# A hand-placed slot table for the attention half steps, per-block norms at both ends, and a held-back load: one decoder layer on eight cores

## The chip, the cores and the metric

The kernel runs on the 8 cores of one Trainium2 chip. Every core runs the same program on its own 4096 of the 4 x 8192 tokens, plus a halo of 128 tokens ahead of them; nothing is exchanged between cores. The metric is the device time of the slowest core in microseconds (us).

A core has a matmul engine (PE; its weight loads are listed as PEld), a vector engine (DVE), a scalar engine (ACT), GpSimd (POOL) and a queue engine (SP) that here only issues DMAs. Each engine runs its own instructions strictly in order and waits on semaphores for the others.

## What is computed

```python
def rms_norm(x, gain):
    xf = x.astype(jnp.float32)
    y = xf * lax.rsqrt(jnp.mean(xf * xf, axis=-1, keepdims=True) + RMS_EPS)
    return (y * gain.astype(jnp.float32)).astype(x.dtype)

def swiglu(u, w_in, w_out):
    gate, up = jnp.split(u @ w_in, 2, axis=-1)
    return (jax.nn.silu(gate) * up) @ w_out

# one layer, D_MODEL 1024, D_FF 2816, 8 query heads of 64 with 2 key heads, window 128
h = h + 0.5 * swiglu(rms_norm(h, g_ffn1), w_ffn1_in, w_ffn1_out)
u = rms_norm(h, g_mix); q, k, v, gate_b, gate_c, xc = split(u @ w_mix_in)
attn = sliding_window_attention(rope(q), rope(k), v, sinks)      # blocks of 128
conv = gate_b * causal_conv3(gate_c * xc)
h = h + concat(rms_norm(attn), rms_norm(conv)) @ w_mix_out
h = h + cross_attention(rms_norm(h, g_xattn), rms_norm(mem, g_mem))   # 256 memory tokens
h = h + 0.5 * swiglu(rms_norm(h, g_ffn2), w_ffn2_in, w_ffn2_out)
return rms_norm(h, g_final)
```

## The kernel before

The work is written as one long list of slots. The backbone is the two feed-forward blocks: 8 **jobs** (`JOBS`), four for the first block (f1) and four for the second (f2), each for 1024 tokens. A job has 120 **units** on PE, one in each slot: 88 of gate (`g`) and up (`u`) projections, 8 matmuls of 512 columns each, and 32 output units (`o`), 11 matmuls each. Gate units are followed by a tanh on ACT (L997) and two products on DVE (L1191, L1199); output units only by a residual add on DVE (L1206). Their results go through three of the eight PSUM banks in turn, so PE can run at most three units ahead of DVE.

Everything else is hung into these slots as **steps**. The attention, convolution and cross-attention work goes by **half** (`H` 0 to 7, 512 tokens): `plan_half` puts the steps of a half at distances from the half's base slot, and the bases lie 90 slots apart (`HSTEP`). Half 0 starts in job 1, half 7 in job 6. `plan` builds the lists, and every engine walks over the same slots: PE does a slot's steps and then its unit; ACT and DVE first finish the unit of the slot before, then do their share of the steps. So a step's place in the list sets its order on each engine, and an engine that waits in a step holds up everything behind it. Nothing else sets the order: no scheduler, no priorities.

The steps that matter here, by the names in the code:

- A norm is a chain over four engines: `sq` (ACT, sum of squares of a block of 128 tokens, L1018 or L1012), `newton` (POOL, mean and power, L1568 and L1572, one for a pair of blocks), `xn` (DVE, scaling, L1219), `T` (PE, eight 128x128 transposes, L725, then a copy of the bank to `uF` or `uM`, L1031). `("FN", j, q)` is the norm of job j's input, four pairs q of blocks; `("N1", H, q)` that before attention, `("N2", H, q)` that before cross-attention, `("FIN", j, q)` the final norm, which ends in `fin` (DVE, L1228) and `store`.
- The scaled blocks lie in two buffers (`xn`), given out in the order in which PE transposes. A third `xn` waits until PE has transposed the first of them.
- Attention, per group i of 0 to 7: `S` (PE, scores), its maximum (DVE), `P` (ACT, exponentials), `R` (DVE, L1352 to L1359), `AT` (PE, transposes, L866), `tri` (DVE), `V` (PE). Convolution, per c of 0 to 3: `xc`, `gc`, `gb` (PE, 8 matmuls each), taps and `y` (DVE, ACT), `ssC` (PE, its sum of squares). `newtonM` is the root of the half's two norms ahead of the output projection `mo`, whose DVE part (L1410) needs it.
- `T`, `AT`, `xc`, `gc`, `gb` and the first part of `mo` take turns on two PSUM banks, so each of them waits until the one two before it has been emptied.
- POOL issues the DMAs of weight tiles between its `newton` steps, in one queue. A tile whose ring slot still holds a weight that is being written back as bf16 waits for that write (`kept`), and what stands behind it on POOL waits too.
- SP issues `hF` (the 1024-token residual block), `xload`, `hM`, stores and write-backs, also in one queue.

At the start SP loads the eight blocks of `hF`, the gain `gF` and the rest in one go, and the first norms, one `newton` for each pair, go ahead of the first unit (slots 1 to 11; job 0 starts at slot 6). At the end the four pairs of `("FIN", 7, q)` stand behind the last output unit.

## Time and profile before

| | us |
|---|---|
| median of 3 runs | 3046.5 |
| their lowest and highest | 2731.29, 3233.29 |
| the profiled execution, device time | 2725.69 |
| its span on the slowest core (core 6) | 2724.1 |
| spans of all eight cores | 2712.5 to 2724.1 |
| PE busy in that span | 2622.3 (96%) |
| DVE, ACT, POOL busy | 1550.8, 874.0, 357.6 |

The timed runs lie far apart; the rows below describe the profiled execution alone, in which all eight cores had a granted TensorE clock of 0.995 to 0.997. PE is busy for 96% of the span, so the question to the profile is where the other 102 us are, and what ends each of those waits.

### The profile page before, as it was taken

The numbers are of one execution on the slowest core, as the hardware profiler recorded it, in microseconds if no ns is written. First come the engines' busy times: TensorE is split into PE (matmuls) and PEld (weight loads), VectorE is DVE, ScalarE is ACT, GpSimd is POOL, SyncE is SP. The second block draws the span as 40 slices with busy tenths as digits, with TensorE's granted clock in tenths as the row PEclk, the third lists the DMA queues.
The fourth block names the chain that finished last, engine by engine and source line by source line (L and its number), as shares of the span: only waits on it lengthen the run. The fifth ranks groups of instructions, "written<-read, shape, count | busy, mean of one in ns | idle before, by whom it ended". The sixth has DMA issues, their size and how long they took to land.

```text
span 2724.1 us, 45487 instructions; the slowest of 8 cores (2712.5 to 2724.1 us)
## 1 busy us (share of the span) xinstructions
PE 2622.3 (96%) x15043; PEld 1357.7 (50%) x15326; DVE 1550.8 (57%) x2942; ACT 874.0 (32%) x1996; POOL 357.6 (13%) x677
## 2 busy tenths in 40 slices
PE   6999999999999999999999999999999999999997
PEld 3544444554455445544554455446544654464443
DVE  4543567547754765466548655675476656645334
ACT  3213433234331334222434232433243432343011
POOL 2100201111111111101111111111111111101000
PEclk9999999999999999999999999999999999999999
DMA  9787999353455238867664435435424472324422
GB/s 195 126 192 182 209 253 278 107 176 129 160 176 176 93 113 224 221 180 171 173 207 170 129 132 176 165 120 171 171 94 138 147 253 85 131 83 147 151 84 83
DMA packets 127012, 434.01 MB, mean 159 GB/s; under 512 B 15040, under 2 KB 20800, under 8 KB 126784
## 3 DMA queue, kind: packets, MB, share of 16 engines
q0 software_dynamic: 64960, 235.14, 32.9%
q1 hardware_dynamic: 61824, 195.93, 21.1%
q8 instruction: 130, 2.13, 0.3%
q14 instruction: 98, 0.80, 0.1%
...
## 4 chain that ended last, share of the span: by engine, by line
PE 88%; DVE 4%; DMA 3%; issue 3%; ACT 1%; POOL 1%; DVEq 0%; SPq 0%; ACTq 0%; POOLq 0%
PE ps L682 83%; PE ps L725 2%; DVE xn L1219 1%; DMA xst<-x 1%; DMA k_in<-wt 1%; DMA vo<-stage 1%; DVE hF L1228 1%; PE ps L840 1%; DMA hF<-x 1%; PE ps L877 1%; PE ps L854 1%; ACT junk L1018 1%; PE ps L866 0%; POOL sm L1572 0%; PE ps L768 0%
## 5 line engine op out<-in xcount | busy, mean ns | idle before, releaser
L682 PE MATMUL ps<-uF,wt 128*128 128x512 bf16 x5482 | 1266.7, 380 | 13.7 <-DVE sg L1191 4.5
L682 PEld LDWEIGHTS ps<-uF,wt 128*128 128x128 bf16 x5632 | 546.3, 98 | 637.3 <-issue 22.0
L682 PE MATMUL ps<-wt,act 128*128 128x512 bf16 x2739 | 626.0, 379 | 4.7 <-DVE sg L1191 0.7
L997 ACT ACTIVATE sg<-ps 128x512 f32<-128x512 f32 (+1 forms) x374 | 216.3, 578 | 891.2 <-PE ps L682 778.4
L682 PEld LDWEIGHTS ps<-wt,act 128*128 128x128 bf16 x2816 | 273.0, 98 | 318.3 <-issue 4.4
L1191 DVE SCALAR_TENSOR_TENSOR sg<-sg,ps 128x512 f32<-128x512 f32 (+1 forms) x374 | 246.7, 660 | 248.4 <-ACT sg L997 247.2
L1206 DVE SCALAR_TENSOR_TENSOR hF<-ps,hF 128x512 f32<-128x512 f32 x256 | 176.6, 690 | 319.1 <-PE ps L682 302.3
L1199 DVE TENSOR_TENSOR act<-sg,ps 128x512 bf16<-128x512 f32 x352 | 241.9, 687 | 126.0 <-PE ps L682 103.6
L682 PE MATMUL ps<-uM,wt 128*128 128x512 bf16 x1050 | 251.7, 379 | 7.3 <-issue 2.7
L682 PE MATMUL ps<-wt,mixT 128*128 128x256 bf16 (+1 forms) x1522 | 241.8, 308 | 8.8 <-ACT uF L1031 7.2
L682 PEld LDWEIGHTS ps<-wt,mixT 128*128 128x128 bf16 x1536 | 147.3, 98 | 81.6 <-issue 13.7
L682 PEld LDWEIGHTS ps<-uM,wt 128*128 128x128 bf16 x1088 | 101.1, 98 | 128.4 <-issue 15.7
L1582 POOL DMA_DIRECT2D wt<-k_in x121 | 65.4, 542 | 582.1 <-PE ps L682 366.1
L682 PE MATMUL ps<-wt,uM 128*128 128x256 bf16 (+1 forms) x1280 | 137.8, 262 | 0.0
L1410 DVE SCALAR_TENSOR_TENSOR hM<-ps,mx,hM 128x512 f32<-128x512 f32 x128 | 94.2, 748 | 71.0 <-PE ps L682 42.4
L1031 ACT COPY uF<-ps 128x1024 bf16<-128x1024 bf16 x60 | 60.6, 1011 | 211.9 <-PE ps L725 211.8
L725 PE MATMUL ps<-cbf,xn 128*128 128x128 bf16 x1056 | 82.3, 222 | 44.1 <-DVE xn L1219 39.8
L682 PEld LDWEIGHTS ps<-wt,uM 128*128 128x128 bf16 x1280 | 113.6, 98 | 18.8
L725 PEld LDWEIGHTS ps<-cbf,xn 128*128 128x128 bf16 x1056 | 70.1, 99 | 77.9 <-issue 54.3
L1080 ACT ACTIVATE pfour<-ps,soft 128x128 f32<-128x128 f32 x256 | 90.6, 369 | 53.5 <-DVE soft L1338 53.5
L1018 ACT ACTIVATE junk<-hM 128x1024 bf16<-128x1024 f32 x64 | 67.5, 1055 | 120.3 <-DMA hM<-h 63.7
L1318 DVE TENSOR_REDUCE soft<-ps 128x2 f32<-128x512 f32 x64 | 44.2, 691 | 102.5 <-PE ps L682 102.4
...
## 6 DMA issues: line engine op xcount, KB each, us to landing
...
```

Source lines behind the costliest of these rows:

```text
L682: m = e.matmul(out, lhsT=a, rhs=b, start=i == 0, stop=i == len(pairs) - 1)
L725: m = e.transpose(psb(b)[:, kc * 128:(kc + 1) * 128], t[:, kc * 128:(kc + 1) * 128], identb)
L997: e.activation(out=t[:, 0:n], in_=ps[:, B.of(unit), 0:n], func=AF.Tanh, scale=0.5).then_inc(*act_gate.tick(("sg", unit)))
L1018: e.activation(out=junk[:, :], in_=src, func=AF.Square, accum_out=t[:, 0, i:i + 1]).then_inc(*act_norm.tick(("ss", nk, i), ("junk", junk_n ...
L1031: e.copy(out=dst, in_=psb(B.of(key)).rearrange("p (k c) -> p k c", k=KC)).then_inc(*act_out.tick(("free", key), *names))
L1080: m = e.activation(out=pf4[f][:, n, :], in_=ps[:, B.of(key), h2 * 256 + 128:h2 * 256 + 256], func=AF.Exp, bias=soft[i][:, 0, n:n + 1], acc ...
L1191: e.scalar_tensor_tensor(out=t[:, 0:n], in0=t[:, 0:n], scalar=1.0, in1=ps[:, B.of(gate), 0:n], op0=ALU.add, op1=ALU.mult).then_inc(*dve_ff ...
L1199: e.tensor_tensor(out=dst, in0=t[:, 0:n], in1=up, op=ALU.mult).then_inc(*dve_ffn.tick(("free", unit), ("sgread", gate), ("act", j, c, s)))
L1206: e.scalar_tensor_tensor(out=dst, in0=ps[:, B.of(unit), :], scalar=0.25, in1=dst, op0=ALU.mult, op1=ALU.add).then_inc(*dve_ffn.tick(("free ...
L1318: e.tensor_reduce(out=t[:, 0, 0:2], in_=ps[:, B.of(key), :].rearrange("p (h n) -> p h n", h=2), axis=AX.X, op=ALU.max, negate=True).then_i ...
L1410: e.scalar_tensor_tensor(out=hb, in0=ps[:, B.of(key), :], scalar=mx[2 * (H % 2) + part][:, 2, blk:blk + 1], in1=hb, op0=ALU.mult, op1=ALU. ...
L1582: e.dma_start(out=t[:, :, :], in_=tile_src(key).rearrange("p (k n) -> p k n", n=t.shape[2])).then_inc(*landed.tick(("tile", key)))
```

## The change

A table `AT` now holds, for each kind of step of a half, its distance from the half's base, where the code had formulas. A table `JOINT` holds the slots of each job's input norms, with a slot for each of the two `sq` and the two `T` of a pair. The first norms and the last ones get one root for each block instead of one for a pair (`by_block`). The last norm's steps stand between the last output units. SP waits for block 2 of `hF` before it issues blocks 4 and on. The number of matmuls and of all DVE and ACT instructions is the same; POOL has 16 more.

```diff
+AT = {
+    "hM": (-14, -12),
+    "N1sq": (-8, -4),
+    "N1xn": (-4, -2),
+    "N1T": (-1, -2, -1, 0),
...
+    "AT": (15, 19, 25, 28, 32, 36, 40, 44),
...
-    norm(("FN", 0, 0), 1, 1, 2, 3)
-    norm(("FN", 0, 1), 2, 2, 4, 5)
-    norm(("FN", 0, 2), 6, 6, 7, 8)
-    norm(("FN", 0, 3), 8, 8, 9, 10)
+    for q, (sq, scaled, transposed) in enumerate(((1, 2, 3), (2, 4, 5), (6, 7, 8), (8, 9, 10))):
+        for i in range(2):
+            put(sq, "sq", ("FN", 0, q), i)
+            put(sq, "newton", ("FN", 0, q), i)
+            put(scaled, "xn", ("FN", 0, q), i)
+            put(transposed, "T", ("FN", 0, q), i)
...
-    for q in range(4):
-        for i in range(2):
-            put(b + 1 + q, "sq", ("FIN", 7, q), i)
-        put(b + 1 + q, "newton", ("FIN", 7, q))
-        for i in range(2):
-            put(b + 2 + q, "fin", ("FIN", 7, q), i)
-            put(b + 2 + q, "store", 7, 2 * q + i)
+    for blk in range(8):
+        q, i = blk // 2, blk % 2
+        put(b - 7 + blk, "sq", ("FIN", 7, q), i)
+        put(b - 7 + blk, "newton", ("FIN", 7, q), i)
+        put(b - 6 + blk, "fin", ("FIN", 7, q), i)
+        put(b - 6 + blk, "store", 7, blk)
...
+    def by_block(nk):
+        return nk[0] == "FN" and nk[1] == 0 or nk[0] == "FIN" and nk[1] == 7
...
+            if b == 4:
+                for s in seen.need(("hF", 0, 2)):
+                    e.wait_ge(*s)
```

What moves in a half, in slots from its base (before, now): `sq` and `newton` of N1's first pair from -6 to -8; the first block's `T` from -3 to -1, behind the second block's at -2; `S`, `P`, `R`, `AT`, `tri` of groups 0 and 1 one slot earlier; `AT` 2 one later; `gb` 1 one earlier, `gb` 2 one later, `gb` 3 with its `ssC` and the convolution's `newtonM` two earlier; `tri` 7 and `XS` 1 and 5 one earlier, `XS` 6 one later; two `mo` of the second part by one slot. Of the joint norms, job 3's input has its third pair's `xn` one slot earlier and three `sq` moved by one or two, job 4's one `T` one later and one pair's `xn` one earlier, job 6's one `T` two later and one a slot earlier; the others stay.

**The norm ahead of half 3 (slots 420 to 424).** Here job 3 (the first f2 job) is in its gate and up units. PE before; `L725` is a `T`, `uF,wt_316` a unit, `uM,wt_317` the key projection that starts the half:

```order
L725 MATMUL ps<-cbf,xn_51 128x128 x8
L682 MATMUL ps<-uF,wt_316 128x512 x8
L725 MATMUL ps<-cbf,xn_52 128x128 x8
L682 MATMUL ps<-uF,wt_316 128x512 x8
L725 MATMUL ps<-cbf,xn_51 128x128 x8
L682 MATMUL ps<-uF,wt_316 128x512 x8
L725 MATMUL ps<-cbf,xn_52 128x128 x8
L682 MATMUL ps<-uF,wt_316 128x512 x8
L682 MATMUL ps<-uM,wt_317 128x512 x8
```

PE now, from the same unit on:

```order
L719 MATMUL ps<-uF,wt_316 128x512 x8
L762 MATMUL ps<-cbf,xn_51 128x128 x8
L719 MATMUL ps<-uF,wt_316 128x512 x8
L762 MATMUL ps<-cbf,xn_52 128x128 x8
L762 MATMUL ps<-cbf,xn_51 128x128 x8
L719 MATMUL ps<-uF,wt_316 128x512 x8
L762 MATMUL ps<-cbf,xn_52 128x128 x8
L719 MATMUL ps<-uF,wt_316 128x512 x8
L719 MATMUL ps<-uM,wt_317 128x512 x8
```

The first transposes stand one unit later, and the pair's first block is transposed behind its second (here `xn_52` holds the first block). POOL at the same place before; `sm_99` and `sm_100` are the roots of N1's two pairs, `wt_324` the load that waits for a write-back:

```order
L1582 DMA wt_322<-w_ffn_in 128x2048
L1582 DMA wt_323<-k_cx 128x2048
L1582 DMA wt_324<-w_ffn_out 128x2048
L1568 TENSOR_SCALAR sm_99<-sm_99 128x2
L1572 TENSOR_TENSOR sm_99<-sm_99,mhalf 128x2
L1568 TENSOR_SCALAR sm_100<-sm_100 128x2
L1572 TENSOR_TENSOR sm_100<-sm_100,mhalf 128x2
```

POOL now:

```order
L1619 DMA wt_322<-w_ffn_in 128x2048
L1605 TENSOR_SCALAR sm_99<-sm_99 128x2
L1609 TENSOR_TENSOR sm_99<-sm_99,mhalf 128x2
L1619 DMA wt_323<-k_cx 128x2048
L1619 DMA wt_324<-w_ffn_out 128x2048
L1605 TENSOR_SCALAR sm_100<-sm_100 128x2
L1609 TENSOR_TENSOR sm_100<-sm_100,mhalf 128x2
```

The first pair's root now stands ahead of two loads, the second pair's is where it was.

**The seam of jobs 5 and 6 (slots 736 and 737, half 6).** PE before; `xn_51` and `xn_52` are the first pair of job 6's input, `ones,sqc_77` is `ssC` 3, `wt_485,mixT` the units of `mo`, `wt_486` to `wt_488` an output unit, `cbf,pbfour` `AT` 7:

```order
L725 MATMUL ps<-cbf,xn_51 128x128 x8
L889 MATMUL ps<-ones,sqc_77 128x1 x4
L682 MATMUL ps<-wt_485,mixT 128x512 x8
L682 MATMUL ps<-wt_486,act 128x512 x4
L682 MATMUL ps<-wt_487,act 128x512 x4
L682 MATMUL ps<-wt_488,act 128x512 x3
L725 MATMUL ps<-cbf,xn_52 128x128 x8
L866 MATMUL ps<-cbf,pbfour 128x128 x4
L682 MATMUL ps<-wt_485,mixT 128x512 x4
```

PE now:

```order
L926 MATMUL ps<-ones,sqc_77 128x1 x4
L719 MATMUL ps<-uF,wt_484 128x512 x16
L719 MATMUL ps<-wt_485,mixT 128x512 x8
L719 MATMUL ps<-wt_486,act 128x512 x4
L719 MATMUL ps<-wt_487,act 128x512 x4
L719 MATMUL ps<-wt_488,act 128x512 x3
L762 MATMUL ps<-cbf,xn_51 128x128 x8
L903 MATMUL ps<-cbf,pbfour 128x128 x4
L719 MATMUL ps<-wt_485,mixT 128x512 x4
```

`ssC` 3 stands two units earlier, and no transpose is left between it and `mo`. At the seam of jobs 2 and 3 `ssC` 3 moves in the same way, but the transpose stays.

**The end on DVE.** The last rows before; `hF<-ps,hF` is an output unit's residual add, `hF<-hF,sm,gF` a `fin`:

```order
L1206 SCALAR_TENSOR_TENSOR hF<-ps,hF 128x512 x16
L1228 SCALAR_TENSOR_TENSOR hF<-hF,sm_99,gF 128x1024 x2
L1228 SCALAR_TENSOR_TENSOR hF<-hF,sm_100,gF 128x1024 x2
L1228 SCALAR_TENSOR_TENSOR hF<-hF,sm_101,gF 128x1024 x2
L1228 SCALAR_TENSOR_TENSOR hF<-hF,sm_102,gF 128x1024 x2
```

And now, the last eight of them:

```order
L1265 SCALAR_TENSOR_TENSOR hF<-hF,sm_100,gF 128x1024
L1243 SCALAR_TENSOR_TENSOR hF<-ps,hF 128x512
L1265 SCALAR_TENSOR_TENSOR hF<-hF,sm_101,gF 128x1024
L1243 SCALAR_TENSOR_TENSOR hF<-ps,hF 128x512
L1265 SCALAR_TENSOR_TENSOR hF<-hF,sm_101,gF 128x1024
L1243 SCALAR_TENSOR_TENSOR hF<-ps,hF 128x512
L1265 SCALAR_TENSOR_TENSOR hF<-hF,sm_102,gF 128x1024 x2
```

Six of the eight `fin` now stand between residual adds, and two behind the last one.

## Rows read from the trace of the kernel before

**Rows 1.** The page: the span, and each engine's busy time

```profile
span 2724.1 us, 45487 instructions; the slowest of 8 cores (2712.5 to 2724.1 us)
...
PE 2622.3 (96%) x15043; PEld 1357.7 (50%) x15326; DVE 1550.8 (57%) x2942; ACT 874.0 (32%) x1996; POOL 357.6 (13%) x677
```

**Rows 2.** PE's waits: waited for, us in total, times, longest

```profile
PE ps L725 <- DVE xn L1219: 39.8, 16, 13.8
```

**Rows 3.** Timeline of PE, start: start us, us, work, [idle before <-releaser]

```profile
23.45 1.01 PE L725 MATMUL ps<-cbf,xn 128*128 128x128 bf16 x8 [7.52 <-DVE xn L1219]
...
26.60 6.33 PE L682 MATMUL ps<-uF,wt 128*128 128x512 bf16 x16 [0.94 <-DVE uF L1429]
...
39.53 0.61 PE L725 MATMUL ps<-cbf,xn 128*128 128x128 bf16 x8 [2.25 <-DVE xn L1219]
```

**Rows 4.** Timeline, start: SP's loads, ACT's square, POOL's root, DVE's scaling

```profile
2.44 3.85 SPq L1622 DMA_DIRECT2D hF<-x  x6
...
19.55 1.06 ACT L1018 ACTIVATE junk<-hF 128x1024 bf16<-128x1024 f32 x1 [3.11 <-DMA hF<-x]
...
21.20 0.72 POOL L1572 TENSOR_TENSOR sm<-sm,mhalf 128x2 f32<-128x2 f32 x1
...
22.02 2.48 DVE L1219 SCALAR_TENSOR_TENSOR xn<-hF,sm,gF 128x1024 bf16<-128x1024 f32 x2 [5.29 <-POOL sm L1572]
```

**Rows 5.** Timeline of PE at the norms ahead of halves 1, 3 and 5

```profile
595.18 0.61 PE L725 MATMUL ps<-cbf,xn 128*128 128x128 bf16 x8 [0.89 <-DVE xn L1219]
...
1137.59 1.01 PE L725 MATMUL ps<-cbf,xn 128*128 128x128 bf16 x8 [5.28 <-DVE xn L1219]
1138.40 3.41 PE L682 MATMUL ps<-uF,wt 128*128 128x512 bf16 x8
...
1142.09 1.89 PE L682 MATMUL ps<-uF,wt 128*128 128x512 bf16 x7
...
1668.71 0.61 PE L725 MATMUL ps<-cbf,xn 128*128 128x128 bf16 x8 [0.61 <-DVE xn L1219]
```

**Rows 6.** Timeline of POOL at the norm ahead of half 3

```profile
1134.39 0.53 POOL L1582 DMA_DIRECT2D wt<-w_ffn_out  x1 [14.24 <-ACT junk L1018]
...
1135.33 0.71 POOL L1572 TENSOR_TENSOR sm<-sm,mhalf 128x2 f32<-128x2 f32 x1
```

**Rows 7.** Timeline of PE and DVE, seams of jobs 2 and 3, 5 and 6

```profile
991.31 1.02 PE L682 MATMUL ps<-wt,mixT 128*128 128x512 bf16 x4 [1.46 <-ACT uF L1031]
...
994.98 1.41 DVE L1410 SCALAR_TENSOR_TENSOR hM<-ps,mx,hM 128x512 f32<-128x512 f32 x2 [4.90 <-POOL mx L1572]
...
996.07 0.61 PE L725 MATMUL ps<-cbf,xn 128*128 128x128 bf16 x8 [1.36 <-DVE hM L1410]
...
1030.42 0.61 PE L725 MATMUL ps<-cbf,xn 128*128 128x128 bf16 x8 [0.88 <-DVE hM L1410]
...
2103.37 1.89 PE L682 MATMUL ps<-wt,mixT 128*128 128x512 bf16 x8 [1.25 <-ACT uF L1031]
```

**Rows 8.** Timeline of PE in halves 1, 2 and 4

```profile
650.28 1.67 PE L682 MATMUL ps<-uM,wt 128*128 128x512 bf16 x7 [0.92 <-ACT uF L1031]
...
980.72 0.38 PE L866 MATMUL ps<-cbf,pbfour 128*128 128x128 bf16 x4 [0.78 <-DVE pbfour L1359]
...
1471.74 0.38 PE L866 MATMUL ps<-cbf,pbfour 128*128 128x128 bf16 x4 [0.37 <-DVE pbfour L1359]
```

**Rows 9.** Timeline at the end, DVE, ACT, POOL and SP

```profile
2708.28 0.69 POOL L1572 TENSOR_TENSOR sm<-sm,mhalf 128x2 f32<-128x2 f32 x1
...
2710.79 9.65 DVE L1228 SCALAR_TENSOR_TENSOR hF<-hF,sm,gF 128x1024 f32<-128x1024 f32 x8
2711.30 1.06 ACT L1012 ACTIVATE xjunk<-hF 128x1024 bf16<-128x1024 f32 x1 [1.45 <-DVE hF L1206]
2712.15 8.70 SPq L1636 DMA_DIRECT2D out<-hF  x8
...
2713.46 1.55 POOL L1572 TENSOR_TENSOR sm<-sm,mhalf 128x2 f32<-128x2 f32 x1
```

More of the change, by code:

```diff
@@ L156 @@
 HSTEP = 90
+AT = {
[11 rows of a table added]
+    "tri": (16, 20, 25, 29, 33, 37, 41, 44),
+    "V": (22, 30, 38, 46),
+    "ssA": (24, 32, 40, 48),
+    "xc": (12, 20, 28, 36),
+    "gc": (13, 21, 29, 37),
+    "gb": (16, 23, 33, 38),
+    "y": (17, 24, 34, 39),
+    "ssC": (19, 26, 37, 41),
[12 rows of a table added]
+}
+JOINT = (
[7 rows of a table added]
+)
 AHEAD = 20
@@ L272, in plan @@
             put(b + 60, "gF", ("FN", j + 1))
-            first = [(-36, -28, -25, -18), (-24, -19, -17, -16), (-16, -13, -11, -10), (-11, -8, -6, -5)]
-            mid = [(-34, -26, -23, -16), (-22, -17, -14, -13), (-13, -10, -8, -7), (-7, -2, 1, 2)]
-            last = [(-34, -26, -23, -16), (-22, -17, -14, -13), (-13, -10, -8, -7), (-13, -6, -4, -3)]
-            for q, (load, sq, scaled, transposed) in enumerate(first if j == 0 else last if j == 6 else mid):
+            for q, (load, sq0, sq1, scaled, t0, t1) in enumerate(JOINT[j]):
                 nk = ("FN", j + 1, q)
@@ L280, in plan @@
                         put(end + load, "xload", nk, i)
-                    put(end + sq + i, "sq", nk, i)
+                    put(end + (sq0, sq1)[i], "sq", nk, i)
                     put(end + scaled, "xn", nk, i)
-                    put(end + transposed + i, "T", nk, i)
-                put(end + sq + 1, "newton", nk)
+                    put(end + (t0, t1)[i], "T", nk, i)
+                put(end + sq1, "newton", nk)
     b1 = base[1]
@@ L318, in plan_half @@
     for b in range(4):
-        put(1 if H == 0 else -14 + 2 * (b // 2), "hM", H, b)
+        put(1 if H == 0 else AT["hM"][b // 2], "hM", H, b)
     if H:
         for q in range(2):
+            sq, xn = AT["N1sq"][q], AT["N1xn"][q]
             for i in range(2):
-                put(2 * q - 6, "sq", ("N1", H, q), i)
-            put(2 * q - 6, "newton", ("N1", H, q))
-            for i in range(2):
-                put(2 * q - 4, "xn", ("N1", H, q), i)
-                put(2 * q - 3 + i, "T", ("N1", H, q), i)
+                put(sq, "sq", ("N1", H, q), i)
+                put(xn, "xn", ("N1", H, q), i)
+                put(AT["N1T"][2 * q + i], "T", ("N1", H, q), i)
+            put(sq, "newton", ("N1", H, q))
     else:
@@ L346, in plan_half @@
         if i % 2:
[L347 to L348 removed]
+            put(AT["V"][i // 2], "V", H, i // 2)
+            put(AT["ssA"][i // 2], "ssA", H, i // 2)
     for c in range(4):
         if H == 0:
[L351 to L357 removed]
@@ L358, in plan_half @@
-    put(49, "newtonM", H, 0)
+            put(AT["xc"][c], "zhalo", H, c)
+        for name in ("xc", "gc", "gb", "y", "ssC"):
+            put(AT[name][c], name, H, c)
+    put(max(AT["ssC"]), "newtonM", H, 1)
+    put(max(AT["ssA"]) + 1, "newtonM", H, 0)
     for m in range(8):
-        put(43 + m * 3 // 4, "mo", H, 1, m // 4, m % 4)
-        put(49 + m * 3 // 4, "mo", H, 0, m % 2, m // 2)
-    put(43, "gM", (H, "xat"))
+        put(AT["mo1"][m], "mo", H, 1, m // 4, m % 4)
+        put(AT["mo0"][m], "mo", H, 0, m % 2, m // 2)
@@ L363, in plan_half @@
+    put(AT["gM"][0], "gM", (H, "xat"))
     if H < 7:
-        put(44, "cs", H + 1)
+        put(AT["gM"][0] + 1, "cs", H + 1)
     for q in range(2):
+        sq, xn = AT["N2sq"][q], AT["N2xn"][q]
         for i in range(2):
-            put(53 + 2 * q, "sq", ("N2", H, q), i)
-        put(53 + 2 * q, "newton", ("N2", H, q))
-        for i in range(2):
-            put(55 + 2 * q, "xn", ("N2", H, q), i)
-            put(57 + 2 * q + i, "T", ("N2", H, q), i)
+            put(sq, "sq", ("N2", H, q), i)
+            put(xn, "xn", ("N2", H, q), i)
+            put(AT["N2T"][2 * q + i], "T", ("N2", H, q), i)
+        put(sq, "newton", ("N2", H, q))
@@ L622, in dve_copies, with n_root @@
         return nk[0] == "FN" and nk[1] == 0 and i == 1
+    def by_block(nk):
+        return nk[0] == "FN" and nk[1] == 0 or nk[0] == "FIN" and nk[1] == 7
+    def n_root(nk, i):
+        return ("root", nk, i) if by_block(nk) else ("root", nk)
     def n_width(nk):
@@ L1216, in scale @@
             t = xn[r_xn.of((nk, i))]
-            for s in seen.need(*ready, landed, ("root", nk), ("xnread", *prev) if prev is not None else None):
+            for s in seen.need(*ready, landed, n_root(nk, i), ("xnread", *prev) if prev is not None else None):
                 e.wait_ge(*s)
@@ L1225, in final @@
             g, landed = n_gain(nk)
-            for s in seen.need(landed, ("root", nk), ("ss", nk, i)):
+            for s in seen.need(landed, n_root(nk, i), ("ss", nk, i)):
                 e.wait_ge(*s)
```

51 lines of the change are left out of this document (19 added, 32 removed), and 25 rows, old and new, of tables (AT, JOINT).

## The prediction, made before the changed kernel was run

> **What bounds the kernel now.** First the page: PE is busy for 96% of the span [rows 1], so only PE's own idle time, and the work before its first and after its last matmul, can be won. Then PE's waits: the largest group by far is transposes that wait for a scaled block, 39.8 us in 16 waits [rows 2]. Then the timeline of PE, gap by gap. Up to the first unit at 26.60 PE does nothing but 32 transposes [rows 3]; behind its last matmul some 14 us pass, in which DVE runs eight final scalings in a row [rows 9]; in between lie some forty gaps of 0.3 to 5.3 us, each where a hand-placed step stands one or two slots too early for what it needs [rows 5, 7, 8]. The other engines' busy time is not the measure: DVE is idle for 43% of the span, yet it ends most of these gaps, because it runs strictly in the order of the list.
>
> The sum is made against the profiled execution: 2725.7 us, span 2724.1. That is 5.6 below the lowest of the timed runs and 321 below their median; I forecast for executions like the profiled one.
>
> **The end.** Before, DVE starts the eight `fin` at 2710.79, after the last residual add, and needs 9.65 us; SP issues the last store at the end of its row, 2712.15 + 8.70 = 2720.85 [rows 9]. Now seven of the eight can be done before block 7 asks. Per block, from the end of its residual add, which for block 7 is 2710.8, since DVE goes on to its first `fin` at once: 0.5 to the square (2710.79 to 2711.30), 1.06 and about 0.2 for its read-out, 0.4 for mean and hand-over as between load and power in [rows 6] (1134.39 + 0.53 to 1135.33), power 0.69 [rows 9], hand-over 0.1, scaling 1.28. That is 4.2 in all, against 2.4 from one block to the next; while block b's root runs, DVE adds block b+1 and scales b-1. So block 7's scaling ends at 2715.0, its store is issued at 2715.1, and with the row's last 0.33 us SP is done at 2715.4. **Gain 2720.85 - 2715.4 = 5.4.** PE is not held: DVE's share of a block is 0.69 + 1.28 = 1.97 of 2.4 us. One thing could spoil this: the power on POOL took 0.69 us beside residual adds but 1.55 beside `fin` [rows 9]. Block 7's root should start at 2712.6, when `fin` of block 6 (2.4 us ahead in every step, so 2711.3 to 2712.6) is just over. If they do meet, that costs up to 1.3: gain 4.1.
>
> The Trainium skill (SBUF — State Buffer, "Who interferes with whom") says that a DVE instruction with two SBUF inputs and a GpSimd one that reads SBUF exclude each other for a whole instruction. With it the end's sum is 4.1 if the two meet and 5.4 if not; the longer row above agrees in kind.
>
> **The start.** Before, the pair's root waits for both blocks. Block 3 has landed when ACT starts on it at 19.55; root at 21.20, two scalings at 22.02 of 2.48 together [rows 4], then transposes, copy, first unit at 26.60 [rows 3]. Now block 2, which ACT squared 4 us earlier, is scaled before block 3's root is out, and only one scaling of 1.24 stands on the path: **1.3**. The same happens to the fourth pair, where PE waited 2.25 [rows 3]: its first block's root comes 1.25 us earlier (one square and its read-out), so **1.2**. SP holds back blocks 4 to 7 until block 2 has landed; before, all six from block 2 on were issued within 3.85 us of 2.44 [rows 4], so that blocks 4 to 7 shared the queue with 3. If block 3 lands earlier, all of that is won, up to 3.5 us (then block 1's work and the gain's landing bind); I take **0.5**, because nothing in the trace shows how much they shared. The cost side: block 4 is issued 11 us later than before and is wanted at about 23; two to three us of wait would be the price. Start: 3.0, between -1 and 6.
>
> The Trainium skill (DMA: Bandwidth & Descriptors, "Queues, rings and completion order") has each DMA engine take descriptors in ring order, by which later blocks can't delay block 3: start 2.5 by it, 3.0 by mine.
>
> **The norm ahead of a half.** The first `T` moves one unit later on PE (1.89 us for 8 matmuls) [rows 5]. At halves 1 and 5 that swallows 0.89 and 0.61 [rows 5]: **1.5**. At half 3 the wait is 5.28 us. It is POOL's: the root came at 1135.33, behind a load that had sat until 1134.39 [rows 6]. It now stands ahead of that load, so the first pair is done some 7 us earlier. Late next is the second pair's root, still behind the load; it came 0.9 us after the first. PE then has unit 420, a `T`, unit 421 and a `T` behind it before it asks for that pair, 4.4 us of work; the scaled block is there at about 1137.5, as before. So of 5.28 about 1.2 stay: **4.1**. After the gap the transposes took 1.01 us instead of 0.61 and the next 8 matmuls 3.41 instead of 1.89 [rows 5]: 427 ns for 512 columns, the lower of the clock's two levels (1.2 against 2.4 GHz), after PE had been idle for 5 us. Behind gaps of up to 1.4 us no such row stands [rows 7], so this goes too: **1.9**. At half 7 the second pair waits for a landing; nothing is won. The price of the swap: DVE, in slot -2, now waits for a transpose one unit later, about one unit or 2 us in each of seven halves, with residual products behind it; PE has two banks of lead (3.8 us), so I count 0, and 2 x 7 = 14 if the lead were used up. The two `sq` that stand two slots earlier wait for a landing if it is late; POOL and ACT would carry that on.
>
> **The seams, jobs 2/3 and 5/6.** DVE sat 4.90 us in `mo` for `newtonM`, since `ssC` 3 was just ahead; PE then waited 1.36 for the bank [rows 7]. `ssC` 3 and the root now stand two slots (3.5 us) earlier and off this path. The wait of 1.46 for ACT's copy [rows 7] came from a square that itself waited for `ssC` 3: about 0.5 of it stays at the first seam, none at the second, where the transpose has gone. (1.36 + 0.96) + (1.36 + 1.46) = **5.1**.
>
> **Attention and convolution steps.** Half 1's `gb` 0 waited 0.92 for a copy; `AT` 0 now stands between. `AT` 6 of half 2 waited 0.78; `gb` 3 is now ahead of it [rows 8]. Halves 5 and 6 repeat this: 2 x 1.7 = **3.4**. Job 3's third pair waits 0.88, job 6's `mo` 1.25 for a transpose's copy [rows 7]; both steps move apart: **2.1**. Against this, `AT` 1 stands one unit (1.73 + overhead) earlier, while DVE's work ahead of its `R` stays. Where DVE is full, in half 4 beside four pairs of `fin`, it waited 0.37 already [rows 8] and will wait about 3.7 where the four gaps ahead and behind it made 3.1: **-0.6**. In the other halves it had 1.6 to 2.3 us in hand, so nothing to 0.2. Small gaps that I haven't counted on either side I set against each other.
>
> Middle: 1.5 + 4.1 + 1.9 + 5.1 + 3.4 + 2.1 - 0.6 = 17.5. **Sum: 5.4 + 3.0 + 17.5 = 25.9, so 2725.7 - 25.9 = 2700 us.** Bounds: 2693 with every end good, and executions differ by some 3 us more, so 2690; 2712 with the end at 4.1, the start at 0.5 and half of the middle.
>
> **Rivals.**
> A. *The gaps only move.* Shifts of one slot pay at the step they serve and open a gap at the next one, as in half 4. Then only the two ends count: 2725.7 - 5.4 - 3.0 = 2717. For it: three bank turns couple all these steps. Against it: the two largest terms of the middle (half 3, the seams) remove a cause, not a distance. 0.17.
> B. *The held-back load bites.* Blocks 4 to 7 land late and the pairs 2 and 3 wait instead, 2.5 us net loss at the start: 2700 + 5.5 = 2706. 0.08, inside the range.
> C. *Slower than before:* `AT` 1 one unit early makes a wait in every half, not in half 4 alone. It decides from 25.9 / 8 = 3.2 us in each half; at the 3.7 us of half 4 it costs 29.6 in all, against which 25.9 stand: 2729. Against it speaks the 1.6 us or more in hand elsewhere. 0.03.
>
> The forecast itself, 2690 to 2712, has 0.70, and 0.02 is left for anything else. The range 2690 to 2720 takes in A and B. 2% is 55 us, and about what a measurement of this kernel can tell from no change; no case reaches it. Faster by more 0.01, within 0.98, slower by more 0.01.
>
> **What the changed profile would show.** End: `fin` rows of 1.28 apart by 2.4, and the last matmul 9 us before the end instead of 14. Start: first unit near 24.8, `newton` rows in twos, the wait at the fourth pair near 1. Half 3: a gap near 1.2 at its third transpose, and no unit of 3.41. Seams: DVE's wait for `mx` gone. Half 4: one gap above 2 at `AT` 1. What would make it wrong: gaps above 2 us at new places, above all ahead of `T` at slot -1 or in units behind it (the swap), or a first unit later than 26.

## The result and the profile after

The changed kernel takes 2697.93 us (median of 8 runs, 2695.51 to 2702.04); the kernel before 2731.13 (median of 8). The ratio of the two is **0.9884, with a 95% interval of 0.9872 to 0.9897**: 0.0116 x 2731 = 31.7 us less, within 2%. Three of the eight runs of the kernel before (3020 to 3233 us) were in a slower state, in which the cores of one die show a lower granted clock, so every ratio and mean span here compares the other runs alone. The profiled executions give 2725.7 and 2695.65, so 30.0 less. Forecast were 2700 and a gain of 25.9.

First the page of the changed kernel, its slowest core, beside [rows 1]; then its waits, beside [rows 2].

```profile
span 2694.1 us, 45777 instructions; the slowest of 8 cores (2685.9 to 2694.1 us)
...
PE 2635.5 (98%) x15326; PEld 1357.4 (50%) x15326; DVE 1554.0 (58%) x2942; ACT 874.7 (32%) x1996; POOL 367.0 (14%) x693
```

PE's share rises from 96% to 98%. Gaps of 0.25 us and more in front of a matmul sum to 69.3 us before (core 6) and to 48.9 after (core 4). The rest of the 30 us lies behind the last matmul, in smaller gaps, and in matmuls that no longer run at the lower clock.

Timeline at the end (PE, DVE, SP), beside [rows 9], columns as in [rows 3]:

```profile
2679.82 4.91 PE L719 MATMUL ps<-wt,act 128*128 128x512 bf16 x22
2679.92 9.83 SPq L1676 DMA_DIRECT2D out<-hF  x5
...
2687.32 0.55 POOL L1609 TENSOR_TENSOR sm<-sm,mhalf 128x1 f32<-128x1 f32 x1
...
2688.06 1.28 DVE L1265 SCALAR_TENSOR_TENSOR hF<-hF,sm,gF 128x1024 f32<-128x1024 f32 x1 [1.04 <-POOL sm L1609]
```

PE is done at 2684.73, the last scaling ends at 2689.34, the last store is issued by 2689.75. From the last matmul to there it is 5.0 us, where it was 10.8 (2710.08 to 2720.85), on each of the eight cores.

Start, beside [rows 3, 4]:

```profile
2.44 15.09 SPq L1662 DMA_DIRECT2D hF<-x  x6
...
20.13 1.06 ACT L1055 ACTIVATE junk<-hF 128x1024 bf16<-128x1024 f32 x1 [3.50 <-DMA hF<-x]
...
22.43 1.28 DVE L1256 SCALAR_TENSOR_TENSOR xn<-hF,sm,gF 128x1024 bf16<-128x1024 f32 x1 [3.35 <-POOL sm L1609]
...
25.81 6.15 PE L719 MATMUL ps<-uF,wt 128*128 128x512 bf16 x16 [0.94 <-DVE uF L1466]
...
26.75 1.28 DVE L1256 SCALAR_TENSOR_TENSOR xn<-hF,sm,gF 128x1024 bf16<-128x1024 f32 x1 [1.08 <-POOL sm L1609]
26.99 1.10 POOL L1605 TENSOR_SCALAR sm<-sm 128x1 f32<-128x1 f32 x1 [0.34 <-ACT junk L1055]
```

One scaling stands ahead of the last transposes of the pair now, not two, but block 3 is in later: ACT starts on it at 20.13 instead of 19.55. The last row is new: POOL's mean beside a scaling takes 1.10 us, not 0.19.

Norm ahead of half 3, PE and then POOL, beside [rows 5, 6]:

```profile
1126.13 0.61 PE L762 MATMUL ps<-cbf,xn 128*128 128x128 bf16 x8
1126.58 1.89 PE L719 MATMUL ps<-uF,wt 128*128 128x512 bf16 x8
...
1130.19 0.61 PE L762 MATMUL ps<-cbf,xn 128*128 128x128 bf16 x8 [1.27 <-DVE xn L1256]
```

```profile
1119.47 0.71 POOL L1609 TENSOR_TENSOR sm<-sm,mhalf 128x2 f32<-128x2 f32 x1
...
1126.92 0.54 POOL L1619 DMA_DIRECT2D wt<-w_ffn_out  x1 [6.17 <-DMA k_in<-wt]
...
1127.87 0.72 POOL L1609 TENSOR_TENSOR sm<-sm,mhalf 128x2 f32<-128x2 f32 x1
```

The first pair's root is out at 1120.18, 6.7 us ahead of the held load (1126.92), the second pair's right behind it. Of 5.28 us of wait 1.27 are left, at the third transpose and on this core alone, and the unit behind runs in 1.89. Over the eight cores the wait was 2.7 to 5.4 us before, 4.2 on average.

The seam of jobs 2 and 3, beside [rows 7], and attention block 1 of half 4 with what follows, beside [rows 8]:

```profile
988.31 1.02 PE L719 MATMUL ps<-wt,mixT 128*128 128x512 bf16 x4 [0.39 <-ACT uF L1068]
...
993.40 1.02 PE L719 MATMUL ps<-wt,mixT 128*128 128x512 bf16 x4 [1.02 <-ACT uF L1068]
...
1456.64 0.38 PE L903 MATMUL ps<-cbf,pbfour 128*128 128x128 bf16 x4 [2.70 <-DVE pbfour L1396]
1456.86 0.24 PE L926 MATMUL ps<-ones,sqc 128*128 128x1 bf16 x4
1456.99 2.86 PE L719 MATMUL ps<-uF,wt 128*128 128x512 bf16 x8
```

1.46 became 0.39, the 1.36 behind DVE's wait for `mx` is gone, and 0.91 in front of `mo` is 1.02 now. At half 4 the wait of 2.70 is new, and the eight matmuls behind it take 2.86 instead of 1.89 us.

Spans of single cores differ by up to 12 us within one execution, so the account goes by the mean of the eight cores. For each core and a few units the start in the kernel after is taken from that in the kernel before (one profiled execution each); the difference of two such leads is what the stretch between them won.

| stretch | predicted | measured, us |
|---|---|---|
| start, up to the units behind the fourth pair | 3.0 | 1.8 |
| from there to job 1 | 0 | -2.0 |
| job 1 and half 1, to job 2's last gate units | 1.8 | 1.4 |
| seam of jobs 2 and 3 | 4.0 | 5.7 |
| norm ahead of half 3 | 6.0 | 6.0 |
| rest of half 3, start of job 4 | 0 | 1.4 |
| half 4 | -0.6 | -0.7 |
| half 5 | 1.5 | 2.3 |
| seam of jobs 5 and 6 | 4.9 | 5.3 |
| halves 6 and 7 | 0 | 2.8 |
| behind the last matmul | 5.4 | 5.0 |
| sum, before rounding | 26 | 28.8 |

Each stretch ends at a unit ahead of which both kernels have done the same steps. One unit earlier or later can show up to two us more or less where the table has moved a step across it.

The 28.8 is less than the 31.7 of the ratio in part because the profiled execution of the kernel before was a quick one: the mean span of its cores is 2718.9 us, that of 18 runs beside the first experiments 2722.4.

### The profile page after: what moved, and what is told of

The parts are those of the page before. It is cut to its first block, busy times and chain, and to the rows that moved or that the text cites. A ratio compares the mean times of both kernels' runs of the same rounds, so it can differ in the third digit from the quotient of the medians.

```text
span 2694.1 us, 45777 instructions; the slowest of 8 cores (2685.9 to 2694.1 us)
## 1 busy us (share of the span) xinstructions
PE 2635.5 (98%) x15326; PEld 1357.4 (50%) x15326; DVE 1554.0 (58%) x2942; ACT 874.7 (32%) x1996; POOL 367.0 (14%) x693
## 3 DMA queue, kind: packets, MB, share of 16 engines
q1 hardware_dynamic: 61824, 195.93, 21.7%
## 4 chain that ended last, share of the span: by engine, by line
PE 93%; DMA 3%; DVE 2%; issue 1%; ACT 1%; POOL 0%; SPq 0%; DVEq 0%; POOLq 0%; ACTq 0%
PE ps L719 88%; PE ps L762 2%; PE ps L877 1%; DMA vo<-stage 1%; DMA hF<-x 1%; PE ps L914 1%; DVE xn L1256 1%; DMA xst<-x 1%; PE ps L891 1%; PE ps L903 1%; DMA k_in<-wt 0%; PE ps L805 0%; ACT pfour L1117 0%; DVE hF L1265 0%; DMA h<-hM 0%
## 5 line engine op out<-in xcount | busy, mean ns | idle before, releaser
L719 PE MATMUL ps<-uF,wt 128*128 128x512 bf16 x5632 | 1285.0, 380 | 5.7 <-DVE sg L1228 4.8
L719 PE MATMUL ps<-wt,act 128*128 128x512 bf16 x2816 | 634.8, 380 | 0.5 <-DVE sg L1228 0.5
L719 PE MATMUL ps<-uM,wt 128*128 128x512 bf16 x1088 | 257.7, 380 | 2.8 <-ACT xs L1197 1.0
```

What stands on the lines that cost most here:

```text
L719: m = e.matmul(out, lhsT=a, rhs=b, start=i == 0, stop=i == len(pairs) - 1)
```

## Experiments: the parts one at a time

Every ratio below is against the kernel before, run on the same chip. Since the parts are worth a few us, the mean of the eight cores' spans over the compared runs is given too, with a 95% interval; by it the whole change is worth 31.2 us (2722.4 to 2691.2). These two come from different rounds of runs, the first from the 18 runs of the kernel before beside the first experiments, the second from the nine runs of the changed kernel; a difference between a variant and the changed kernel below is taken across rounds too, and the kernel before alone lay between 2721.4 and 2722.5 in four rounds.

**The new end alone**, block-wise from the residual adds on:

```diff
-    for q in range(4):
-        for i in range(2):
-            put(b + 1 + q, "sq", ("FIN", 7, q), i)
...
+    for blk in range(8):
+        q, i = blk // 2, blk % 2
+        put(b - 7 + blk, "sq", ("FIN", 7, q), i)
...
```

> The kernel before with the new end alone (block-wise roots, scalings and stores of job 7). Theory: in the changed kernel the last store was issued 5.0 us behind the last matmul instead of 10.8, and the eight cores lost 5.0 us on average behind their last matmul, so here the time falls by 5.0 us (4 to 6; ratio 0.998) and the last matmul stands where it stood. Rival: the end's gain belongs to the tables (another order ahead of job 7's last units); then the tail shortens by less than 3 us here or the last matmul comes later.

Measured: 0.9984 (0.9974 to 0.9995), mean span 5.1 ± 1.3 us less. As the theory has it. From the last matmul to the last store's issue it is 5.3 us on each core. One part of the expectation did not show: in the profiled execution the last matmul stands 4.3 us later on average than in the profile before, not where it stood. Some 2 us of that come up to job 1 and 1.3 at half 3, and this kernel touches neither place. There PE waits for a landing, and POOL's held load shows it (its slowest core, half 3):

```profile
1140.59 0.53 POOL L1617 DMA_DIRECT2D wt<-w_ffn_out  x1 [17.57 <-DMA k_in<-wt]
...
1143.79 1.01 PE L760 MATMUL ps<-cbf,xn 128*128 128x128 bf16 x8 [8.61 <-DVE xn L1254]
```

In the four variants that leave this norm alone (new end, new start, joints, attention) the wait is 3.2 to 8.7 us over the cores, 5.0 to 6.2 on average, against 4.2 in the profile before.

**The new start alone**, and **the changed kernel with the old start**; in both the diff is the loop over the four pairs of job 0 and SP's wait:

```diff
-    norm(("FN", 0, 1), 2, 2, 4, 5)
...
+            put(sq, "newton", ("FN", 0, q), i)
...
```

> The kernel before with the new start alone (block-wise roots of job 0, blocks 4 to 7 held back until block 2 has landed). Theory: the lead of the start is lost inside job 0. In the changed kernel the eight cores led by 1.1 us at slot 10 and by -0.3 us at the first unit of job 1, since the wait for the third pair ahead of job 1 ends with a landing that comes at the same time in both kernels. So: first unit 0.5 to 1.5 us earlier, first unit of job 1 within 0.7 us of before on average over the cores, time within 1 us. Rival (the prediction's term): the start's gain of 1 to 3 us lives to the end of the run.

Measured: 0.9990 (0.9979 to 1.0000), mean span 1.8 ± 1.6 us less.

> The changed kernel with the old start (roots by pair, no held-back loads). The start alone gave 1.8 us with an interval of 0.2 to 3.4 (mean over the cores in undisturbed runs). Theory: what the start wins is mostly lost at the landing ahead of job 1, so this is 0 to 1.5 us slower than the changed kernel, that is ratio 0.9884 to 0.9890 to the kernel before. Rival (the prediction's term of 3.0): 3 us slower or more, ratio 0.9895 or above.

Measured: 0.9891 (0.9873 to 0.9910), mean span 28.5 ± 2.5 us less. That is 0.7 in 1000, 1.9 us, behind the whole change, and 2.7 by the mean span; neither is clear of its interval. The profiles say more, since seven of the kernels have the new start and seven the old one. Their averages over the cores (us, with the spread from kernel to kernel):

| | old start | new start |
|---|---|---|
| block 3 landed | 19.5 ± 0.3 | 19.9 ± 0.1 |
| first unit starts | 26.7 ± 0.3 | 25.8 ± 0.1 |
| a tanh of job 0 behind the fourth pair | 63.8 ± 0.3 | 62.1 ± 0.2 |
| first residual add of job 0's second half | 288.4 ± 0.6 | 287.5 ± 0.2 |
| a tanh in job 1 | 354.5 ± 1.1 | 354.0 ± 0.5 |

So the new start is worth 1.7 us in job 0, not 3.0. The last row leaves out two kernels with the new start whose edits act just ahead of it. By that row 0.4 us is left at job 1, with an uncertainty of about 1: my theory that the lead is mostly lost at the landing ahead of job 1 fits, and a lead of 1.4 is not excluded. The timed runs, 1.8 ± 1.6 for the start alone, don't decide either.

**The changed kernel without SP's wait** (blocks 4 to 7 no longer held back):

```diff
-            if b == 4:
-                for s in seen.need(("hF", 0, 2)):
-                    e.wait_ge(*s)
```

> The changed kernel without SP's wait for block 2 ahead of the loads of blocks 4 to 7. In the changed kernel's trace block 3 landed at 19.1 to 20.3 us over the cores against 17.4 to 19.4 before, so holding the later blocks back did not bring it forward. Theory: their issue has no part in block 3's landing, which is set by what was issued ahead of it; without the wait block 3 lands in the same 19 to 20 us, the first unit starts within 0.5 us of 25.6 us (mean of the cores), and the time is within 1 us of the changed kernel (ratio 0.988 to 0.989). Rival (the prediction's 0.5 us, and up to 3.5): block 3 lands 0.5 to 3 us later without the wait and the first unit with it. Rival of the other sign (its price): blocks 4 to 7 land 1 us or more earlier without the wait and the fourth pair's waits of 0.85 and 1.53 us shrink.

Measured: 0.9891 (0.9874 to 0.9909), mean span 30.7 ± 0.7 less. Timeline of this kernel, SP and ACT:

```profile
2.44 3.64 SPq L1662 DMA_DIRECT2D hF<-x  x6
...
20.28 1.06 ACT L1055 ACTIVATE junk<-hF 128x1024 bf16<-128x1024 f32 x1 [4.04 <-DMA hF<-x]
...
25.97 4.21 PE L719 MATMUL ps<-uF,wt 128*128 128x512 bf16 x12 [0.94 <-DVE uF L1466]
```

All six loads are issued within 3.6 us again, and nothing moves: over the cores block 3 lands at 19.9 us on average (19.8 with the wait, 19.0 in the kernel before), block 4 at 21.7 (21.5 with the wait, 21.6 before), whether it was issued at 4 or at 15 us. SP's wait does nothing measurable, for good or bad. That block 3 lands 0.4 us later in all seven kernels with the new start is therefore not its doing; no run shows what is.

**The first pair's squares and root at slot -8 instead of -6, alone**; and **the first pair's transposes at -1, -2 instead of -3, -2, alone**; and **the changed kernel with the old transposes**:

```diff
-    "N1sq": (-6, -4),
+    "N1sq": (-8, -4),
...
-    "N1T": (-3, -2, -1, 0),
+    "N1T": (-1, -2, -1, 0),
```

> The kernel before with the squares and the root of the first pair ahead of a half in slot -8 instead of -6, and nothing else. Theory: of the 6.0 us won at half 3 the wait behind POOL's held load is the cause, and the one-slot swap of transposes on PE only adds cover; so the wait of 5.28 us and the matmuls at the lower clock go here too, 4.5 to 6 us are won at half 3, less than 1 us elsewhere, time 5 us less. Rival: without the swap PE runs into the second pair's wait and into the halves' small waits; then less than 3 us are won at half 3.

Measured: 0.9968 (0.9955 to 0.9980), mean span 7.3 ± 1.8 us less. Of this 5.8 us are won at half 3 (mean of the cores), 1.0 at half 1, 0.8 at half 5. Against the longer waits in the profiles of the new end, the new start, the joints and the attention distances it would be 0.6 to 2.3 us more. PE at half 3 on its slowest core, without a wait and without a slow unit:

```profile
1136.58 0.61 PE L761 MATMUL ps<-cbf,xn 128*128 128x128 bf16 x8
1137.03 1.89 PE L718 MATMUL ps<-uF,wt 128*128 128x512 bf16 x8
1138.76 0.61 PE L761 MATMUL ps<-cbf,xn 128*128 128x128 bf16 x8
1139.20 1.89 PE L718 MATMUL ps<-uF,wt 128*128 128x512 bf16 x8
```

> The kernel before with the first pair's transposes ahead of a half one unit later (slots -1 and -2 for -3 and -2), and nothing else. The prediction put 1.5 us on it (waits of 0.89 and 0.61 us at halves 1 and 5) and 0 on DVE's longer wait. But the squares alone, two slots earlier, already won 1.0 and 0.8 us at halves 1 and 5. Theory now: the swap alone still swallows these two waits, since the transposes ask 1.9 us later, so 1.5 us plus up to 1.9 us of the wait at half 3: 2 to 4 us less. Rival: the wait moves to the block's second transpose or to DVE's scaling behind it, and the swap alone wins less than 1 us or costs up to 14.

Measured: 1.0006 (0.9996 to 1.0016), mean span 0.3 ± 1.4 us more. At half 1 the lead grows by 1.5 us at the transposes and shrinks by 1.3 up to the output units. The rival holds: the swap alone is worth nothing.

> The changed kernel with the first pair's transposes ahead of a half back at slots -3 and -2. Alone, the swap won 1.5 us at half 1 and lost 1.3 again within the half, in all 0.3 us slower with an interval of -1.2 to 1.7. Theory: the root two slots earlier is what pays, the swap is worth nothing in the changed kernel either: within 1.5 us of the changed kernel (ratio 0.988 to 0.989), half 3's wait at most 0.6 us longer. Rival (the prediction's term): the swap swallows what the earlier root leaves, so this is 2 us or more slower, with waits of 0.5 us or more at the first transposes of halves 1, 3 and 5.

Measured: 0.9886 (0.9870 to 0.9902), mean span 29.2 ± 1.3 us less. That is 0.5 us behind the whole change by the ratio and 2.0 by the mean span, so the time doesn't decide between the theory's 1.5 and the rival's 2. The waits do for halves 1 and 5: no core waits at their first transposes, so the earlier root has removed those waits alone. At half 3 three cores of eight wait at the third transpose, 0.7 to 1.9 us, where one did (1.27): the swap is worth some 0.3 us there.

**The joints' slots and the fourth convolution step alone** (`JOINT` as in the change; of the convolution `gb` 3, its `y` and `ssC` 3). The expectation names the third step too, but the edit leaves `gb`, `y` and `ssC` of c = 1 and 2 as they were. Of job 3's input norm two `sq` move, by two slots each, not three:

```diff
-    "gb": (16, 24, 32, 40),
+    "gb": (16, 24, 32, 38),
...
-    "ssC": (19, 27, 35, 43),
+    "ssC": (19, 27, 35, 41),
```

> The kernel before with the slot table of the joints' norms (jobs 1 to 6) and the third and fourth convolution steps (gb, y, ssC) as in the changed kernel, the attention steps and the norms ahead of a half as before. Theory: the 11.0 us won at the two seams (5.7 and 5.3, average of the cores) come from ssC 3 and the root standing two slots earlier, and where three waits stood close together the lower clock behind them (matmuls of 1003 us and around it) goes with them: 9 to 12 us less. Rival: the attention steps' uneven distances (AT 6, AT 7) carry half of it; then 4 to 7 us less.

Measured: 0.9944 (0.9921 to 0.9966), mean span 14.0 ± 3.0 us less, from two runs of it only. It is the largest part. In its profile the seams won 4.3 and 4.9 us on average, and four other places 0.6 to 1.4 each: 0.6, 0.9 and 0.9 where `ssC` 3 of halves 1, 5 and 7 stands, and 1.4 in half 3 and at the seam of jobs 3 and 4 together. `JOINT` changes nothing near the first three. What stood there is the seams' own chain, DVE in `mo` behind `newtonM`, with less to wait for. Half 5, DVE and PE before, then DVE now:

```profile
1809.33 1.41 DVE L1410 SCALAR_TENSOR_TENSOR hM<-ps,mx,hM 128x512 f32<-128x512 f32 x2 [1.66 <-POOL mx L1572]
...
1810.33 0.38 PE L866 MATMUL ps<-cbf,pbfour 128*128 128x128 bf16 x4 [0.43 <-DVE hM L1410]
```

```profile
1804.14 1.40 DVE L1446 SCALAR_TENSOR_TENSOR hM<-ps,mx,hM 128x512 f32<-128x512 f32 x2
```

So of this part some 2.4 us, and the waits behind `mx` at the seams, belong to the fourth convolution step; no run parts the rest of it from `JOINT`. PE at its first seam:

```profile
990.78 1.02 PE L718 MATMUL ps<-wt,mixT 128*128 128x512 bf16 x4 [0.39 <-ACT uF L1067]
...
995.88 1.02 PE L718 MATMUL ps<-wt,mixT 128*128 128x512 bf16 x4 [1.02 <-ACT uF L1067]
```

These are the waits of the whole change. The clock speaks for itself in the windows by stretch, first the kernel before, then this one (us, PE busy, granted clock as a share, DMA share, GB/s):

```profile
990.00:1010.00 20.00, 16.00 (x79) 0.91 0.36 115
```

```profile
993.00:1013.00 20.00, 18.61 (x112) 1.00 0.27 85
```

0.09 x 20 = 1.8 us of the first seam were PE at the lower of its two levels, behind the waits of 1.46, 1.36 and 0.91. Before, three of eight cores show 0.91 there, the others 1.00, so that it is 0.7 us on the average core; at the second seam none falls. That the first seam won 4.3 here and 5.7 in the whole change is not the seam's doing: behind it, from 1034 to 1051 us, six cores of this execution have a granted clock of 0.81 for 4.5 to 15 us, as four cores have in the kernel with the new end alone, and none in the kernel before.

**The attention distances alone** (`S`, `P`, `R`, `AT`, `tri`, `XS`, `XP`, `XR`, `mo0`):

```diff
-    "AT": (16, 20, 24, 28, 32, 36, 40, 44),
+    "AT": (15, 19, 25, 28, 32, 36, 40, 44),
...
```

> The kernel before with the attention and cross-attention steps (S, P, R, AT, tri, XS, XP, XR, mo) at the changed kernel's distances; convolution, joints and norms as before. Theory: it loses 1.5 to 2.5 us at half 4 (one wait of some 2.7 us at AT 1 and matmuls at the lower clock behind it) and wins that back in the other halves (gb 0 of halves 1 and 5, AT 0 of half 4), so the time is within 3 us. Rival (the prediction's terms): 1.7 us of gain in halves 1 and 5 each with only 0.6 lost at half 4, and 0.9 at each seam: 2 to 5 us less. Rival of the other sign: an early AT 1 costs in most halves, more than 5 us slower.

Measured: 0.9994 (0.9984 to 1.0003), mean span 0.9 ± 1.4 us less. Half 4 loses 1.2 us on average, with the same wait:

```profile
1472.26 0.38 PE L902 MATMUL ps<-cbf,pbfour 128*128 128x128 bf16 x4 [2.70 <-DVE pbfour L1395]
```

The six parts sum to 5.1 + 1.8 + 7.3 - 0.3 + 14.0 + 0.9 = 28.8 us of mean span, against 31.2 for the whole. Their intervals together are some 4.5 us wide on either side. One piece of the diff is in none of the six: `gb` 1 one slot earlier and `gb` 2 one later, with their `y` and `ssC`. What it is worth, alone or with the others, is not shown.

## Experiments: what is left

**Final scalings of job 3 behind `R` 1:**

```diff
-                    put(b + 10 + 4 * q, "fin", ("FIN", j - 1, q), i)
-                    put(b + 11 + 4 * q, "store", j - 1, 2 * q + i)
+                    put(b + 11 + 4 * q, "fin", ("FIN", j - 1, q), i)
+                    put(b + 12 + 4 * q, "store", j - 1, 2 * q + i)
```

> The changed kernel with the final scalings of job 3 and their stores one slot later in job 4 (fin after R 1 of half 4 instead of ahead of it). Theory: half 4 loses because DVE does two scalings of 1.28 us ahead of R 1, which AT 1 now asks for one unit earlier; PE waits 2.7 us and then runs 1.7 us longer at the lower clock. With the scalings behind R 1 that wait falls below 1 us, PE's clock stays up at 1455 to 1465 us, and half 4 is 2 to 4 us shorter: ratio to the kernel before 0.987. Rival: DVE is simply full in half 4; then a wait of the same size opens at a unit or at AT 2 in the next ten slots, and nothing is won.

Measured: 0.9871 (0.9854 to 0.9889), mean span 31.9 ± 1.6 us less; median 2696.13. Against the changed kernel the intervals overlap, so the gain in time is not shown; in the profiles half 4 is shorter on each of the eight cores, by 1.5 to 3.0 us, 2.15 on average, and 1.3 us are lost again up to job 1, where this edit touches nothing. DVE of the changed kernel, PE and DVE of this one, and its clock:

```profile
1452.68 2.47 DVE L1265 SCALAR_TENSOR_TENSOR hF<-hF,sm,gF 128x1024 f32<-128x1024 f32 x2
1455.07 0.15 DVE L1389 TENSOR_TENSOR soft<-soft 128x4 f32<-128x4 f32 x1
...
1455.62 0.87 DVE L1396 TENSOR_SCALAR pbfour<-pfour,soft 128x128 bf16<-128x128 f32 x4
```

```profile
1453.50 1.89 PE L719 MATMUL ps<-uF,wt 128*128 128x512 bf16 x8 [0.34 <-DVE sg L1228]
1455.70 0.38 PE L903 MATMUL ps<-cbf,pbfour 128*128 128x128 bf16 x4 [0.31 <-DVE pbfour L1396]
```

```profile
1454.68 0.87 DVE L1396 TENSOR_SCALAR pbfour<-pfour,soft 128x128 bf16<-128x128 f32 x4
1455.47 2.48 DVE L1265 SCALAR_TENSOR_TENSOR hF<-hF,sm,gF 128x1024 f32<-128x1024 f32 x2
```

```profile
1450.00:1470.00 20.00, 19.35 (x99) 1.00 0.54 193
```

2.5 us of scaling stood ahead of `R` 1. Behind it they hold nothing up, the wait is 0.31, and the unit behind it takes 1.89 us on all eight cores (in the changed kernel 2.86 to 3.24 on four of them). This kernel has the lowest time of those tried, but not by more than the intervals.

**Three write-backs of 512 KB from slot 134 to slot 137**, in the changed kernel:

```diff
+        for k, later in ((base[1] - 18, base[1] - 15),):
+            keeps[later] = keeps[k] + keeps[later]
+            keeps[k] = []
```

> The changed kernel with the three write-backs of 512 KB that SP issues in slot 134 moved to slot 137, behind the loads of the third pair of job 1's norm. Theory: PE's wait of 4.3 us at 310 us (3.5 on average over the cores, and 1.7 us more at the lower clock behind it) is the time these loads spend behind 1.5 MB of write-backs in a DMA system that is busy for 100% of 280 to 300 us; with these out of the way the second block lands 3 to 6 us earlier, the wait falls below 1 us, and the time by 3 to 5 us against the changed kernel (ratio 0.987). Rival: the landing is set by POOL's weight loads and by bandwidth as a whole; then the wait stays above 3 us, or comes back in job 1 at a weight that lands later, and the time doesn't move.

Measured: 0.9911 (0.9897 to 0.9925), mean span 22.4 ± 1.7 us less, so 8.8 slower than the whole change. The third pair's wait shrank, as the theory has it, and a wait came back further on, as the rival has it; that the sum would be a loss of 8.8 neither said. PE and ACT of this kernel:

```profile
307.47 0.61 PE L762 MATMUL ps<-cbf,xn 128*128 128x128 bf16 x8 [1.77 <-DVE xn L1256]
329.33 1.01 PE L762 MATMUL ps<-cbf,xn 128*128 128x128 bf16 x8 [8.94 <-DVE xn L1256]
```

```profile
303.56 1.06 ACT L1055 ACTIVATE junk<-xst 128x1024 bf16<-128x1024 f32 x1 [1.49 <-DMA xst<-x]
...
325.42 1.06 ACT L1055 ACTIVATE junk<-xst 128x1024 bf16<-128x1024 f32 x1 [4.20 <-DMA xst<-x]
```

The third pair lands 2.6 us earlier (ACT starts on it at 303.56 instead of 306.16) and 3.0 us are won on average; then the fourth pair, now behind the same 1.5 MB, waits 4.6 to 15.3 us.

**Loads of `w_kv` and `w_q` up to nine slots earlier on POOL**, in the changed kernel:

```diff
-                    gone = max(gone, t["from"] - AHEAD)
+                    gone = max(gone, t["from"] - (29 if key[0] == 0 and key[1] in ("kv", "q") else AHEAD))
```

> The changed kernel with the loads of w_kv and the first two w_q tiles (512 KB each) up to nine slots earlier on POOL's queue, into the stretch of 260 to 275 us in which the DMA engines are busy for less than 90%. Theory: the stretch ahead of job 1 is bound by bandwidth, so that moving write-backs only moved the wait to the fourth pair (waits of 5 to 15 us at 330 us); with 1 MB less in it the third pair's second block lands 2 to 4 us earlier, and of the 3.5 us of wait and the lower clock behind it 2 to 4 us are won against the changed kernel. Rival: these loads hold back the two w_ffn_out loads behind them, or the DMA system is full there too; then within 1 us, or slower with a wait at the output units of job 0.

Measured: 0.9888 (0.9870 to 0.9905), mean span 26.2 ± 1.2 us less, so 5.0 behind the whole change. It is the rival. The wait for the third pair went, but PE waited 5.2 to 8.1 us, on each core, some ten us earlier. PE and POOL:

```profile
298.53 1.01 PE L762 MATMUL ps<-cbf,xn 128*128 128x128 bf16 x8 [8.07 <-DVE xn L1256]
```

```profile
277.73 0.54 POOL L1619 DMA_DIRECT2D wt<-w_q  x1
295.32 0.54 POOL L1619 DMA_DIRECT2D wt<-w_ffn_out  x1 [17.05 <-DMA k_in<-wt]
295.93 0.19 POOL L1605 TENSOR_SCALAR sm<-sm 128x2 f32<-128x2 f32 x1
296.27 0.72 POOL L1609 TENSOR_TENSOR sm<-sm,mhalf 128x2 f32<-128x2 f32 x1
```

It is half 3's pattern once more: the root of the second pair sits on POOL behind a load that waits for a write-back's landing, and the earlier loads made that landing late (295.3; the same load went at 286.32 in the changed kernel).

## Why the prediction came out as it did

2700 against 2697.93, inside 2690 to 2720, "within 2%" at 0.98. The sum of 25.9 is 3 short of the 28.8 that the profiles show and 6 short of the ratio's 31.7. That the time still came within 2 us is partly luck: the base, 2725.7, was a quick execution, some 4 us under the runs that the ratio compares, and this made up for most of the 6. Nor was every step right.

- **The end (5.4).** The mechanism and each step were right, the power not slowed (0.55 us), the scalings 2.4 apart: the last issue came 5.7 us earlier relative to the last matmul. Of this 5.0 reach the span, since 2.0 us pass between the last landing and the end where 0.3 passed; no row says on what.
- **The start (3.0).** 1.7 in job 0, by seven profiles with each start. The 1.3 for one scaling is right: from block 3's landing to the first unit it takes 7.2 us on average with the old start and 5.8 with the new. The step that failed is "**0.5**, because nothing in the trace shows how much they shared": block 3 landed 0.4 us later, not 0.5 earlier, and without SP's wait at the same time. Here the trace agrees with the rule of the Trainium skill that the prediction set beside it (DMA: Bandwidth & Descriptors, "Queues, rings and completion order"): a load issued 11.8 us later landed no later, and the one ahead of it no sooner. The 1.2 at the fourth pair was mis-sized, at 0.8: the second block's mean on POOL was taken as its 0.19 of before and took 1.10 beside a scaling. How much of the 1.7 lives past job 1 is open.
- **Half 3 (4.1 + 1.9 = 6.0).** 6.0 measured. The cause named, the load held ahead of the root, is shown by the root's move alone (5.8 of it), and the lower clock goes with the wait. The exact match is luck: the wait ends with a landing that differs from execution to execution, and beside the profiles of the four variants that leave this norm alone it would have been 6.6 to 8.3.
- **Halves 1 and 5 (1.5).** Wrong in the cause. "The first `T` moves one unit later", "that swallows 0.89 and 0.61" is what the swap alone did and gave back in the same half; the root two slots earlier won 1.0 and 0.8 by itself. DVE's price of 0 for the swap held in so far as the swap cost nothing in sum. That "at half 7 nothing is won" missed about 1.1 us.
- **The seams (5.1, with `AT` 6 and the pairs behind 8.9).** Right in kind, 11.0 measured, on average. The step that failed is "Behind gaps of up to 1.4 us no such row stands": three such gaps stood in 7 us, and the granted clock was 0.91 over 20 us around them, 1.8 us on the slowest core that I did not count. On the average core this is 0.7 of the 2.1 that are missing. The waits that went at the two seams sum to 8.8 on average, close to the 8.9 forecast; the remaining 1.5 stands in no gap that the rows show.
- **Attention and convolution (3.4, of it 1.8 for `gb` 0).** Both `gb` 0 waits went, and a wait of 0.49 and 0.50 in front of `gc` 0 of the same halves came. Half 5 won more for two waits at `AT`: one behind `hM` went (0.43), one behind `pbfour` fell from 0.62 to 0.27.
- **Half 4 (-0.6).** -0.7 measured, from two errors that cancel: the wait was forecast at 3.7 and was 2.70, but the clock behind it was not priced, 0.9 us on the average core. Its cause, scalings ahead of `R` 1, is shown by the kernel that moved them.
- **"Small gaps ... I set against each other".** The largest miss: outside the places named the kernel with the joints' table and the fourth convolution step won 0.6 to 1.4 us at each of four more, three of them by the mechanism that the prediction gives for the seams. `ssC` 3 moves in every half, and I priced it in two. Each was a step of the diff that I could have walked through as I did the large ones.

Of the rivals, A (the gaps only move, 2717) is refuted for the roots and for the joints with the fourth convolution step, and true of the swap, the attention distances and `gb` 0. B needed blocks 4 to 7 to land late; they did not. C found its wait in half 4 alone.
